# Diagonal gate blocks of an expert retrieval: from ScalarE copies to VectorE

### Which function is being tuned?

```python
def block(args):                       # a block of 128 tokens
    xt, it, gt = args                  # h2, expert indices, gates
    a = jnp.einsum('td,tkd->tk', xt.astype(f32), u_tab[it].astype(f32))
    a = jax.nn.gelu(a, approximate=False) * gt
    return jnp.einsum('tk,tkd->td', a, v_tab[it].astype(f32))
```

### What was edited?

ScalarE's `diagonals` and VectorE's gate product go. In `gated`, VectorE makes each 128x128 block with one operation, identity (or `sel`, for the sample unit) times the gelu value of the partition times the gate of the partition, the latter read with stride zero as the second tensor. The wait for the free slot (`v_acc`) moves from ScalarE to VectorE with it, ahead of the next round's dot products, and TensorE's wait for `diag_sb` now is on VectorE.

```diff
@@ scalar
-            def diagonals(i):
-                pick = sel if place(ROUNDS[i][0])[2] else ident
-                act.wait_ge(ag_sb, i + 1)
-                act.wait_ge(v_acc, (i + 1) * G)
-                for j in range(G):
-                    last = A.activation(diag[:, i % R, j, :], pick[:], ACT.Copy, scale=a4[:, i % R, 2, j:j + 1])
-                last.then_inc(diag_sb, 1)
-
             def step(i):
                 u, k = ROUNDS[i]
-                if i:
-                    diagonals(i - 1)
                 act.wait_ge(dots, i + 1 + R)
@@ vector
             def gated(i):
 
                 u, k = ROUNDS[i]
+                own = sel if place(u)[2] else ident
                 dve.wait_ge(gelu_sb, i + 1)
-                V.tensor_tensor(a4[:, i % R, 2, :], a4[:, i % R, 1, :], gates[:, u % 2, G * k:G * k + G],
-                                ALU.mult).then_inc(ag_sb, 1)
+                dve.wait_ge(v_acc, (i + 1) * G)
+                for j in range(G):
+                    c = G * k + j
+                    last = V.scalar_tensor_tensor(diag[:, i % R, j, :], own[:], a4[:, i % R, 1, j:j + 1],
+                                                  gates[:, u % 2, c:c + 1].to_broadcast([P, P]), ALU.mult, ALU.mult)
+                last.then_inc(diag_sb, 1)
```

More of the change, by code:

```diff
@@ L231, in trunk @@
         v_in = [sem(f"v_in{i}") for i in range(SLOTS_UV)]
-        dots, gelu_sb, ag_sb, diag_sb, v_acc = sem("dots"), sem("gelu_sb"), sem("ag_sb"), sem("diag_sb"), sem("v_acc")
+        dots, gelu_sb, diag_sb, v_acc = sem("dots"), sem("gelu_sb"), sem("diag_sb"), sem("v_acc")
         c_in, wa_in = sem("c_in"), [sem(f"wa_in{i}") for i in range(3)]
@@ L821, in _ @@
             closing(step, final)
-            diagonals(len(ROUNDS) - 1)
             final(TILES)
@@ L1241, in _ @@
             dve.wait_ge(const_in, 32)
+            dve.wait_ge(sel_in, 16)
             program(head, body, tail, step, modulation)
```

### What does the profiler show before the change?

One profiled execution on the slowest core, in us unless ns is written; L12 is line 12 of the kernel. 1 busy time (PEld: TensorE's weight loads), 2 busy tenths in 40 slices (PEclk: granted clock), 3 DMA queues, 4 the chain that ended last, 5 costly groups with the idle time before them and its releaser, 6 DMA issues.

```text
span 4065.1 us, 52121 instructions
## 1 busy us (share of the span) xinstructions
PE 2912.0 (72%) x18500; PEld 1618.1 (40%) x18500; DVE 2661.8 (65%) x6276; ACT 1043.0 (26%) x2490; POOL 2344.1 (58%) x2218
## 2 busy tenths in 40 slices
PE   4577678678766778586687768766876687675756
PEld 3346236335423544262355335422542355242402
DVE  0338766865876686467757665876587658764764
ACT  0112322412332141223222222332233222312121
POOL 0003774675576467446754775577657764774565
PEclk7788789788877888787888879868887888787858
DMA  7767999999999999999998999999999999999998
GB/s 269 281 245 291 410 396 416 384 407 397 401 374 384 386 395 372 328 378 372 399 405 328 395 383 415 395 401 390 413 398 395 389 406 393 391 363 359 348 343 324
DMA packets 362538, 1515.85 MB, mean 373 GB/s; under 512 B 44168, under 2 KB 46472, under 8 KB 341768
## 3 DMA queue, kind: packets, MB, share of 16 engines
q0 software_dynamic: 316480, 1151.48, 73.1%
q1 hardware_dynamic: 39056, 301.81, 18.7%
q10 hardware_dynamic: 6744, 59.25, 3.9%
HBM read 1492.05 MB, written 22.35 MB: 373 GB/s over the span
## 4 chain that ended last, share of the span: by engine, by line
DVE 27%; PE 24%; DMA 23%; issue 12%; POOL 9%; ACT 3%; ACTq 1%; SPq 0%; DVEq 0%; POOLq 0%
DMA vbuf<-in_peer_v,idxs 10%; DVE ubuf L1236 9%; DMA ubuf<-in_peer_u,idxs 8%; PE ACC L1525 6%; POOL ubuf L562 5%; PE B L1503 5%; POOL vbuf L571 4%; PE B L1490 2%; PE ACC L1531 1%; DMA W<-in_w_big 1%; PE B L1306 1%; PE B L1281 1%; DVE J L1092 1%; DVE J L1125 1%; DVE J L1129 1%
## 5 line engine op out<-in xcount | busy, mean ns | idle before, releaser
L562 POOL DMA_INDIRECT ubuf<-in_peer_u,idxs x1088 | 1180.6, 1085 | 1186.3 <-issue 626.9
L1525 PE MATMUL ACC<-vbuf,diag 64*64 64x512 f32 x4096 | 1256.4, 727 | 632.4 <-DMA vbuf<-in_peer_v,idxs 492.4
L571 POOL DMA_INDIRECT vbuf<-in_peer_v,idxs x1088 | 1145.6, 1053 | 505.8 <-issue 314.6
L1236 DVE CUSTOM_DVE_ANT_0 ubuf<-ubuf,h2p 128x1024 f32<-128x1024 f32 x960 | 1144.9, 1222 | 260.4 <-DMA ubuf<-in_peer_u,idxs 259.6
L1527 PE MATMUL ACC<-vbuf,diag 64*64 64x512 f32 x4096 | 1256.3, 728 | 0.0
L1525 PEld LDWEIGHTS ACC<-vbuf,diag 64*64 64x64 f32 x4096 | 281.6, 154 | 1349.8 <-issue 598.7
L770 ACT ACTIVATE diag<-ident,a 128x128 f32<-128x128 f32 x1024 | 355.2, 394 | 1090.6 <-DVE a L1191 1057.6
L778 ACT ACTIVATE a<-a 128x2 f32<-128x2 f32 x544 | 110.4, 203 | 923.9 <-DVE a L1236 913.7
L1306 PE MATMUL B<-hT,W 128*128 128x128 f32 x2560 | 310.9, 285 | 19.0 <-DMA W<-in_w_big 14.8
L1306 PEld LDWEIGHTS B<-hT,W 128*128 128x128 f32 x2560 | 303.9, 200 | 51.4 <-issue 25.7
L1503 PEld LDWEIGHTS B<-hT,W 128*128 128x128 f32 x2560 | 291.3, 193 | 35.6 <-issue 31.5
(11 more groups left out here) (268 smaller groups left out, 3520.0 us busy)
## 6 DMA issues: line engine op xcount, KB each, us to landing
W<-in_w_big SPq DMA_DIRECT2D x110, 2048.0 KB, 10.9
ubuf<-in_w_ada ACTq DMA_DIRECT2D x16, 2048.0 KB, 11.9
ubuf<-in_peer_u,idxs POOLq DMA_INDIRECT x1088
vbuf<-in_peer_v,idxs POOLq DMA_INDIRECT x1088
vbuf<-in_w_ada ACTq DMA_DIRECT2D x8, 2048.0 KB, 13.5
W<-in_w_misc SPq DMA_DIRECT2D x10, 1056.0 KB, 8.5
J<-dram_mod SPq DMA_DIRECT2D x10, 1024.0 KB
J<-dram_mod SPq DMA_DIRECT2D x10, 512.0 KB
```

Source lines behind the costliest of these rows:

```text
L562: g.indirect_dma_start(out=ubuf[:, i % R, e % G, :], out_offset=None, in_=ins["peer_u"], in_offset=off).then_inc(u_in[e % SLOTS_UV], 16)
L571: g.indirect_dma_start(out=vbuf[:, v // G % R, v % G, :], out_offset=None, in_=ins["peer_v"], in_offset=off).then_inc(v_in[v % SLOTS_UV], 16)
L1236: last = V.tensor_tensor_reduce(row, row, h2s[u], 1.0, 0.0, ALU.mult, ALU.add, a4[:, i % R, 0, j:j + 1])
L1525: T.matmul(ACC[0][rows, :], diag[rows, i % R, j, rows], vbuf[rows, i % R, j, 0:512], start=first, stop=done, skip_group_check=True)
```

### What were the times without the change?

| | |
|---|---|
| time, median of 3 (lowest, highest) | 4059.61 us (4055.25, 4066.64) |
| profiled execution, own time | 4067.0 us |
| its span | 4065.1 us |
| TensorE matmuls busy | 2912.0 us (72%) |
| VectorE busy | 2661.8 us (65%) |
| GpSimd busy | 2344.1 us (58%) |
| ScalarE busy | 1043.0 us (26%) |
| HBM traffic | 373 GB/s over the span |

### What happened to the run time?

Change in run time: +3.3%.

The changed kernel takes 4198.51 us (median; 4192.54 to 4200.70) against 4063.12 us beside it: a ratio of 1.0334, 95% interval 1.0313 to 1.0354. That is 135 us slower.

What follows compares the result with a forecast made beforehand. No single engine was taken to bound the kernel (chain of waits: 27% VectorE, 24% TensorE, 23% DMA). The terms +63, +10 and -30 us sum to +43 us, forecast 4,100 us, range 4,050 to 4,145.

Steps and rivals of the forecast that it cites:

- VectorE bears 230 us more: VectorE's two block operations (0.58 us) for one gate product (0.16): 0.42 us more a round, 230 us over 544 rounds.
- Of this 63 us is paid: At the dot products (L1236), 9% of the chain, some 300 of them each bring half of 0.42 us: +63 us.
- A block that is ready 0.4 us sooner gives 30 us back: At TensorE's weight loads, 109 waits for blocks shorten by about 0.4 us: at most -44 us, perhaps -30 on the chain.
- The slot wait on VectorE costs about 10 us: VectorE itself waits for the block's free slot, where ScalarE's copies waited 27 us: up to +27, taken as +10.
- The rival, 3,980 us if the block waits came from ScalarE's hop: At TensorE's block waits (363 us): a third gone, 40 us paid on VectorE, about 3,980 us; faster by over 0.3%: 0.18.

### Why was the prediction wrong?

The cause: the change puts 0.45 us more on VectorE in every round, 243 us in all, and over half of this reaches the end. Work on VectorE alone shows it: adding 200 us of operations that nobody reads to the old kernel, with the blocks left on ScalarE, cost 104 us (interval 82 to 117). At that rate (0.52) the change's 243 us come to 126 of the 135 us measured. So everything else about the move (the hop saved, ScalarE's relief, the new order) nets about 9 us, inside what these runs can tell. The price is highest in the 221 of 544 rounds in which VectorE has no idle time to hide the work in: there alone, 82 us added cost 62 us. By which road VectorE's time reaches the end isn't separated: its dot products come later, and they hold up GpSimd's gathers for longer (below).

Point by point:

- *VectorE bears 230 us more.* Right: 243 us. A block operation was put at 290 ns and took 348; two of them overlap, so the round grew by 0.45 us where 0.42 was forecast. The Trainium skill (VectorE: DVE Perf Modes, The TRN2 errata) says that a VectorE operation from SBUF bears a fixed cost whatever its size. The trace agrees: 54 columns took 269 ns, 128 took 348 and 1,024 took 1,285; as an estimate, a straight line through the three leaves some 210 ns of each that doesn't grow with the columns.
- *Of this 63 us is paid.* This is the step that failed. It took the dot products' 9% of the chain of waits as the count of rounds that pay, some 300 dot products at half of the 0.42 us each. But that share is one path's division among lines, and it leaves out the rest of VectorE's work on the path. The better count was to be had from the same trace: VectorE was idle for at most 0.6 us in 221 of 544 rounds. These took 120 us longer in the changed kernel. Picking rounds in this way gives 16 us even in a run whose time didn't change; the other 104 us are 0.47 us a round, all of what was added. As an estimate, 221 rounds at 0.45 us make 99 us, a time of 4,160 us; the rest of the 135 us came from rounds with slack. Extra work in these rounds alone cost 62 us for 82 us added; extra work in all rounds cost 104 us for 200, so the other rounds passed on about a third. Why rounds with slack pay at all isn't shown.
- *A block that is ready 0.4 us sooner gives 30 us back.* It gave little that shows. TensorE's weight loads waited 349 us for blocks in place of 363; in the old kernel with extra work on VectorE and the way through ScalarE kept they waited 372 us. So that way is at most a small part of what they waited for. That they wait for a late VectorE fits the 1,094 us that ScalarE waited for VectorE's gate product, but no run isolates it. Making the blocks behind the next dot products, a pair of them later, even took 41 us off (4157.3 us); VectorE's wait for gelu then no longer stood ahead of those products.
- *The slot wait on VectorE costs about 10 us.* It cost nothing: with twice the slots the wait was gone, and the kernel took 4197.0 us against 4198.5.
- *The rival, 3,980 us if the block waits came from ScalarE's hop.* The hop went and 349 us of the 363 stayed, so they didn't.

GpSimd's longer gathers may be the road by which part of this is paid. They took 128 us more in the changed kernel, and GpSimd's idle time ahead of them stayed (1,692 and 1,696 us). Over five kernels, all with more work on VectorE, the longer gathers matched the loss within 8 us; a sixth, with extra work in the 221 rounds alone, had 77 us for a loss of 62. A write put ahead of every `peer_v` gather in the old kernel added 111 us to GpSimd's busy time and left the time at 4056.95 against 4057.20 us, but this settles little: the write ran in a gap of 0.3 us that stands ahead of every gather anyway, and the gathers were put off by 16 us in all.

The gathers are lengthened by VectorE's dot products. A gather that started during one ended 0.81 us after it (median of those over 1 us), where a gather beside an idle VectorE took 0.94 us. About as many gathers started in a dot product in both kernels (859 and 854 of 2,176), but with 0.52 us of it left in place of 0.30, and they make up 115 of the 128 us. So the gathers' growth follows the shift of the dot products that VectorE's added time brings. How much of the 135 us runs through it, and how much through late dot products alone, no run separates. The Trainium skill (SBUF — State Buffer, Who interferes with whom) says that a VectorE operation with two inputs in SBUF contends with a GpSimd one that reads SBUF. The traces agree for the dot products, which read two tensors in SBUF beside gathers that read their indices there. The second input of the added operations is not the main price: extra work with one input lengthened the gathers by 85 us and with two inputs by 104.

TensorE's granted clock also fell, 0.826 to 0.817 in the profiled executions, and its busy time rose by 29 us. The old kernel with 200 us more on VectorE, which leaves TensorE's work alone, shows 0.816: the lower clock comes with VectorE's added work. It isn't needed for a loss: with extra work in the 221 rounds alone the profiled execution shows 0.827 and 2907.7 us of TensorE, no worse than the old kernel's 0.826 and 2912.0, and 62 us were lost (over all executions the clock was 0.823 to 0.827, the old kernel's beside it 0.823 to 0.833). How much of the 135 us runs through the clock wasn't separated.

### What carries over to other kernels?

To price work added to an engine that is 65% busy, count the steps in which that engine has no idle time, for a first estimate (here 99 of the 135 us); neither its mean share nor one line's share of the chain gives it. Taking 365 us from an engine that waits for others (ScalarE waited 1,094 us for VectorE ahead of its copies) is worth nothing if the work lands on the engine that it waits for. When another engine's time grows by as much as the loss, lengthen that engine alone before calling it the cause or clearing it, and look in the trace whether its work was put off at all: 111 us more of busy time went into gaps here.

### What did the runs show of the hardware that was not expected?

Two VectorE operations with no wait between them overlap: two block operations of 348 ns spanned 0.61 us, and the next dot product began 0.53 us after the first. An indirect gather on GpSimd is no fixed cost: with an unchanged program its mean for `peer_v` went from 1,053 to 1,160 ns when only VectorE's program and ScalarE's had changed. It took 0.94 us beside an idle VectorE, and when it started during a dot product with two inputs in SBUF it was held until that ended: gathers of over 1 us ended 0.81 us after the dot product (median, in both kernels). GpSimd's gap of 0.3 us ahead of each gather took in a write of 0.12 us at no cost.
